# One kernel, two moves in its load queue: the state steps a group earlier, and one scan load behind the output weights

**Profile.** One profiled execution on the slowest core, in us unless ns is written; L12 is line 12 of the kernel. 1 busy time (PEld: TensorE's weight loads), 2 busy tenths in 40 slices (PEclk: granted clock), 3 DMA queues, 4 the chain that ended last, 5 costly groups with the idle time before them and its releaser, 6 DMA issues.

```text
span 1372.4 us, 24856 instructions
## 1 busy us (share of the span) xinstructions
PE 1276.9 (93%) x9696; PEld 1111.7 (81%) x9696; DVE 916.6 (67%) x1336; ACT 706.2 (51%) x1025; POOL 310.5 (23%) x304
## 2 busy tenths in 40 slices
PE   4899999999998999943999999999999999999992
PEld 4789999888887888832898889888898888888881
DVE  5345122251377555587888898888888898888976
ACT  5335321101145444314766677667766777666762
POOL 1032222010032232022123313132222313133040
PEclk9999999999999999975999999999999999999996
DMA  7113165314148765119799999999999999999994
GB/s 255 47 39 113 45 208 170 122 60 122 62 131 261 206 199 175 52 77 315 271 336 311 307 317 321 330 306 315 318 331 315 298 316 328 331 309 307 296 363 190
DMA packets 242030, 314.74 MB, mean 229 GB/s; under 512 B 16096, under 2 KB 206048, under 8 KB 241968
## 3 DMA queue, kind: packets, MB, share of 16 engines
q1 hardware_dynamic: 226576, 268.54, 59.4%
q0 software_dynamic: 15392, 45.36, 11.2%
HBM read 274.41 MB, written 39.44 MB: 229 GB/s over the span
## 4 chain that ended last, share of the span: by engine, by line
PE 89%; DVE 6%; DMA 2%; ACT 1%; issue 1%; SPq 0%; POOL 0%; DVEq 0%; ACTq 0%; POOLq 0%
PE psum L1851 25%; PE psum L1928 22%; PE psum L1935 10%; PE psum L1951 8%; PE psum L1743 7%; PE psum L1969 4%; PE psum L1960 4%; PE psum L1921 1%; PE psum L1789 1%; PE psum L1790 1%; PE psum L1776 1%; PE psum L1762 1%; DMA woraw<-in_w_out_dram 1%; PE psum L1724 1%; PE psum L1699 1%
## 5 line engine op out<-in xcount | busy, mean ns | idle before, releaser
L1602 DVE TENSOR_TENSOR elo<-eraw,ehi 128x2048 bf16<-128x2048 f32 x192 | 433.1, 2282 | 1.0 <-POOLq L761 1.0
L1055 ACT ACTIVATE ehi<-eraw 128x2048 fp32r<-128x2048 f32 x192 | 362.3, 1902 | 47.0 <-DMA eraw<-in_w_gate_dram 26.2
L1928 PE MATMUL psum<-xc,ehi 128*128 128x320 f32 x2048 | 332.4, 314 | 1.9 <-DVE xc L1607 1.9
L1928 PEld LDWEIGHTS psum<-xc,ehi 128*128 128x128 f32 x2048 | 304.2, 189 | 3.5 <-DVE xc L1607 2.3
L1935 PE MATMUL psum<-xb,elo 128*128 128x160 bf16 x2048 | 164.6, 234 | 0.0
L1615 DVE TENSOR_REDUCE gu<-psum 128x320 f32<-128x640 f32 x128 | 105.0, 820 | 85.1 <-PE psum L1935 84.9
L1935 PEld LDWEIGHTS psum<-xb,elo 128*128 128x128 bf16 x2048 | 139.3, 98 | 13.2 <-issue 0.2
L1851 PE MATMUL psum<-hn_hi,whi 128*128 128x512 f32 (+1 forms) x384 | 138.1, 360 | 5.8 <-DVE wlo L1179 5.8
L1851 PE MATMUL psum<-hn_lo,whi 128*128 128x512 f32 (+1 forms) x384 | 136.6, 356 | 0.0
L1851 PE MATMUL psum<-hn_hi,wlo 128*128 128x512 f32 (+1 forms) x384 | 136.5, 355 | 0.0
L1951 PE MATMUL psum<-ehi,hc 128*128 128x512 f32 x512 | 132.6, 406 | 0.0
(11 more groups left out here) (251 smaller groups left out, 1971.6 us busy)
## 6 DMA issues: line engine op xcount, KB each, us to landing
eraw<-in_w_gate_dram SPq DMA_DIRECT2D x64, 1024.0 KB, 9.6
eraw<-in_w_up_dram SPq DMA_DIRECT2D x64, 1024.0 KB, 9.9
eraw<-in_w_down_dram SPq DMA_DIRECT2D x64, 1024.0 KB, 13.9
wraw<-in_w_in_dram SPq DMA_DIRECT2D x12, 1024.0 KB, 7.6
negm<-negm_d SPq DMA_DIRECT2D x10, 512.0 KB, 7.4
acc_d<-x POOLq DMA_DIRECT2D x10, 512.0 KB, 5.4
tok_d<-tk POOLq DMA_DIRECT2D x10, 512.0 KB, 2.9
v<-v_d SPq DMA_DIRECT2D x18, 256.0 KB, 4.0
```

The source lines that it names most:

```text
L1055: act.activation(f["ehi"][:, j % RING, :], f["eraw"][:, raw_slot(s, j), :], ACT.Copy).then_inc(S["ehi"], 1)
L1602: dve.tensor_tensor(f["elo"][:, j % RING, :], f["eraw"][:, raw_slot(s, j), :], f["ehi"][:, j % RING, :].bitcast(F32), ALU.subtract).then_i ...
L1928: pe.matmul(o[:, 0:2 * NC], hi[:, k, c], x[:, k, :, :].rearrange("p a t -> p (a t)"), start=(k == 0), stop=False, skip_group_check=True)
```

**Old kernel.**

- median of 3 runs: 1373.6 us (1372.49 to 1374.1)
- the profiled execution, its own time: 1374.1 us
- its span: 1372.4 us
- PE busy: 1276.9 us, 93% of the span
- DVE, ACT, POOL busy: 67%, 51%, 23%
- the chain that ended last, PE's share: 89%

**Task.**

```python
hn = rms_norm(x, norm_g)
proj = einsum('bsd,de->bse', hn, w_in)                 # gb, gc, u, q, k, v, o, gates
conv_out = gb * short_conv(gc * u, conv_w)
h_fwd = mlstm_scan(q, k, v, li_f, lf_f)                # chunks of 128 tokens
h_bwd = flip(mlstm_scan(flip(q), flip(k), flip(v), flip(li_b), flip(lf_b)))
# inside mlstm_scan, from chunk to chunk:
#   c_new = decay * c_st + einsum('bhs,bhsk,bhsv->bhkv', w, kc, vc)
#   num = s_mat @ vc + scale_inter * (qc @ c_st)
x = x + concat([conv_out, sigmoid(o) * norm(h_fwd + h_bwd)]) @ w_out
x = x + expert_choice(rms_norm(x, norm2_g))            # router, top-k, 16 SwiGLU experts
y = rms_norm(x, final_g)
```

**Modification.** Three edits. The state steps' places in the list of groups (`KEYS_AT`, and with it `STATE_AT`) begin one group earlier, and the loads of the steps stand one chunk's load earlier in SP's list (`step_after`). In the first step's load, the wait for the stores of k, q and v stands ahead of the eight DMAs of the decays, and not behind them. `load_scan(2)` stands behind the loads of `w_out`, and not ahead of them.

```diff
-    KEYS_AT = [of_chunk[4][5] + 3 * i for i in range(NT - 1)]
+    KEYS_AT = [of_chunk[4][4] + 3 * i for i in range(NT - 1)]
     STATE_AT = [g + 2 for g in KEYS_AT]
...
                     sp.wait_ge(S["colT_ps"], 3)
                     sp.wait_ge(S["rows_out"], 16 * 6)
+                    for q in range(NST):
+                        sp.wait_ge(stg[q], 16 * len([g for g in after_v if stage_no[g] % NST == q]))
                     with nc.allow_non_contiguous_dma(reason="decays by head"):
...
-                    for q in range(NST):
-                        sp.wait_ge(stg[q], 16 * len([g for g in after_v if stage_no[g] % NST == q]))
                 if i >= 2:
                     sp.wait_ge(S["u_ps"], i - 1)
...
-            step_after = [5, 5] + [pgroups[g][0] + 2 for g in STATE_AT[:NT - 3]]
+            step_after = [4, 4] + [pgroups[g][0] + 1 for g in STATE_AT[:NT - 3]]
...
             load_negm(2)
-            load_scan(2)

             sp.wait_ge(S["proj"], NG - 2)
             stored(of_chunk[NCH - 1][1])
             load_mix(0)
             for k in range(4, KD):
                 sp.dma_start(out_raw(k), w_out[0, k * P:(k + 1) * P, :]).then_inc(wo_in[k - 3], 16)
+            load_scan(2)
             sp.wait_ge(S["proj"], NG)
```

**Effect.** The kernel now needs 2.3% more time.

| | before | after |
|---|---|---|
| median | 1373.85 us (4 runs, 1372.49 to 1374.12) | 1405.69 us (4 runs, 1405.41 to 1406.16) |
| ratio | | 1.0234 (95%: 1.0217 to 1.0252) |
| profiled execution, own time | 1374.1 us | 1409.4 us |
| its span | 1372.4 us | 1407.7 us |

The change costs 31.8 us by the medians; 30.3 were forecast. The two profiled executions are 35.3 apart: the one of after is a fifth execution, 3.7 above the median of the four in the table, and that has to be kept in mind wherever sizes are read from it.

A forecast was written before the change was run, and what follows sets the result against it. PE, busy 93% of the span, was taken to bound the kernel, with no waits in the projection. 15.9 + 8.6 + 3.4 + 2.4 = 30.3 us on 1374.1 gave 1404 us; range 1393 to 1413.

The forecast's parts named there:

- PE has no slack in the projection and 11.6 us of cover: Projection, 50 to 400 us: any PE wait lengthens the total; four banks cover 4 x 2.89 = 11.6 us.
- The load of chunk 5: 15.9 us of stop: Start of chunk 4: the load, issued late, delays group 0's eviction, so PE stops 15.9 us before group 4.
- the term of 4.99: SP's list before chunk 5's load: issuing the eight decay loads, now after the wait for stores, takes 4.99 us.
- The load of chunk 6: 8.6: Sums of step 2: `weigh_keys(2)` comes behind the late load's split on DVE, so PE stops 8.6 us.
- Chunks 7 and 8: no stop: Later projection loads: PE has work to cover them, with slack of 5.1 us for chunk 7, 10 for chunk 8.
- The clock: 3.4: Behind the two projection stops: PE's lower granted clock costs 1.7 us each, 3.4 together.
- The bound of 2.8 a stop: Projection stops: the low clock behind each costs PE at most some 2.8 us.
- `load_scan(2)`: 2.4: Scan: queued behind `w_out`, it makes `scores(2)` 6.1 us late; 3.7 is given back, 2.4 lost.
- my bound of 4.1: Scan: upper bound in us on the loss from moving `load_scan(2)`, if the stop also costs the clock once.
- my sentence that later loads do not delay these rows: `w_out` loads before the scan: ring order puts `load_scan(2)` wholly behind them, leaving their landing, last at 415.79, undelayed.
- The shift on its own is worth nothing: Projection: moving keys and sums one group earlier changes neither number nor length, so gains nothing on PE alone.
- the sum of 30.3: Whole kernel: two projection stops, clock loss and scan loss, 15.9 + 8.6 + 3.4 + 2.4 = 30.3 us slower.

The follow-up runs named there:

- undo_decays: The changed kernel with the wait for the stores of k, q and v put back behind the eight loads of the decays: 1401.61 us (1.0202).
- weigh_first: The changed kernel with `weigh_keys(2)` put ahead of `split_low(6)` in DVE's list: 1397.58 us (1.0169).
- shift_only: The kernel before with only `KEYS_AT` (and so `STATE_AT`) one group earlier, loads left in place: 1377.01 us over 10 runs (1.0018).
- after_again: The changed kernel run once more, unchanged, on one chip with the repeat that has `load_scan(2)` put back: 1406.31 us.
- undo_scan: The changed kernel with `load_scan(2)` put back ahead of the `w_out` loads: 1404.04 us (1.0219).
- undo_scan_2: The changed kernel with `load_scan(2)` put back ahead of the `w_out` loads, run again beside the unchanged changed kernel: 1403.96 us.
- scan_only: The kernel before with only `load_scan(2)` moved behind the `w_out` loads: 1379.32 us (1.0035).
- filler: The changed kernel with 100 unread matmuls of 256 columns on PE in the first stop, ahead of group 4: 1465.78 us (1.0660).

**Why the prediction was right, and where it was not.**

1. *PE has no slack in the projection and 11.6 us of cover.* Right: PE finished group 3 and stopped at 178.3 (its stretch began 0.6 later here), where 177.8 was forecast.
2. *The load of chunk 5: 15.9 us of stop.* Measured 4.0 + 11.6 = 15.6. The landing was 8.7 for the 8.0 of the earlier trace rows, and the stretch itself began 0.6 later, which takes most of that back; the rest fits to a few tenths. undo_decays shows the term of 4.99 by itself.
   Against the transfer time on the Trainium skill's page "DMA: Bandwidth & Descriptors" (section "Bandwidth"), 6.15 for 1 MB, the trace of after decides for the slower one with 8.7 and 8.6. The Trainium skill's figure is the busy time of the DMA engines for a load issued from GpSimd, and mine runs from SP's issue to the landing, so they need not agree. Over the traces with these two loads behind other loads the landings are 6.7 to 9.2; where nothing is in front, the kernel before has 5.4.
3. *The load of chunk 6: 8.6.* Measured 9.0. The mechanism, a late load and DVE's order together, is shown by weigh_first and shift_only.
4. *Chunks 7 and 8: no stop.* Right in after; no further row in PE's waits.
5. *The clock: 3.4.* Mis-sized, too small. From the rows of after, 8.47 - 5.78 = 2.7 behind the first stop and (1.99 - 1.03) + (4.48 - 3.07) = 2.4 behind the second: 5.1. The keys inside the first stop add 0.7 (1.12 for 0.44), which I had counted at the full clock: 5.8 in all. I took the price of the stop of 5.8 us in the earlier trace rows. The bound of 2.8 a stop did not hold, 3.4 at the first with the keys; it was read from the five busy microseconds of the earlier trace rows, and the row ahead of them was busy at 0.50 too:

```profile
640.00:645.00 5.00, 2.93 (x12) 2.56 (x13) 2.87 (x4) 4.58 (x6) 1.26 (x3) 0.50 1.10 348
```

   The price is not set by the length of the stop alone. Behind the first stop, two groups took 8.47 (after), 7.92 (after_again), 7.56 (undo_scan), 8.68 (undo_scan_2) and 7.54 (weigh_first), 1.8 to 2.9 lost, where PE's two waits add up to 14.7 to 15.6. Why one pays more than another is open. The sum of the stretch in after comes out: 15.6 + 0.7 + 9.0 + 5.1 = 30.4, measured 30.5.
6. *`load_scan(2)`: 2.4.* Mis-sized in the trace, 4.5, beyond my bound of 4.1; by the medians 1.7 to 5.3. The wait was 7.4 for the 6.1 that I had. I had `load_scan(2)` down 14.8 after the first `w_out` load goes out (419.5 - 404.68); in after it was 16.2 (451.98 - 435.80), 1.4 more. Half of the 1.4 is that the `w_out` rows do not land undisturbed, as I had assumed they would: the last is taken up by ACT 11.1, 10.8 and 11.0 after that issue where `load_scan(2)` stands ahead (before, undo_scan, undo_scan_2), and 11.8, 13.1 and 11.9 where it stands behind (after, after_again, scan_only). So my sentence that later loads do not delay these rows is not borne out.

```profile
447.56 1.15 ACT L958 ACTIVATE woh<-woraw,hgc 128x1024 fp32r<-128x1024 f32 x1 [0.98 <-DMA woraw<-in_w_out_dram]
```

   I had also left out of the 2.4 what the wait does to the clock: `scores(2)` took 2.08 (0.89 for the other tiles in the same chain) and the 48 matmuls behind it 12.20, where at the 0.232 each of the later tiles they are 11.1. 7.4 + 1.2 + 1.1 - 3.7 given back = 6.0, measured 5.9. Some 1.4 comes back in the next stretch, where the kernel before had its own stop of 3.7 and a low clock behind it.
7. *The shift on its own is worth nothing.* Wrong, though it did not show in the sum: shift_only has a stop of 1.5 and 1377.0 us. I had looked at PE's work and at the loads, and not at how long the split and the weighing take from the end of a chunk. In the changed kernel the same keys and sums make the second stop, so this one lies inside it.
8. *The median.* 1404 for 1405.7. Against the trace of after the sum of 30.3 was 4.7 too small (30.5 + 4.5 = 35.0): 1.7 and 2.1 of it are terms 5 and 6, 0.7 the keys. That trace is of an execution 3.7 above the median, and the trace of after_again of one 2.4 above its own. What the executions near the median did not lose, no trace shows, so that the total came within 1.7 us is in part luck.

**What to carry to other kernels.**

In an in-order queue that issues the loads of two streams, a load with a late wait delays everything behind it: before moving one ahead, count from the moment its wait ends, with every DMA issued in between (0.6 us each here, so eight small ones were 5 us), to the instruction that needs the load behind it, and compare with what the consumer can do meanwhile. The loads in front are not free of those behind either: here the `w_out` rows landed 1 to 2 us later. Do the same count on each engine whose list holds both the preparation of a chunk and a small step that another engine waits for; moving the small step ahead of the preparation (weigh_first) took away a whole stop. And price a stop of TensorE with its slow rows in and behind it: here 2 to 3 us more each, and no fixed amount.

**What the runs showed of the hardware that I had not expected.**

One hundred more matmuls ahead of the scan made the expert loop 58 us longer, though no instruction of the loop was changed. PE's longest wait in filler, and then the queue of instruction loads in after and in filler (packets, MB, share of 16 engines):

```profile
PE psum L1932 <- issue: 43.8, 6, 7.9
```
```profile
q8 instruction: 41, 0.67, 0.2%
```
```profile
q8 instruction: 96, 1.57, 0.5%
```

Six times in the experts, some 97 us apart, PE stood for 6 to 8 us with nothing to wait for in the profile, at the first product of an expert, and had a granted clock of 0.50 behind it (0.50 from 818 to 822 us at the first). The loop has seven turns of two experts, so it jumps back six times. The queue of instruction loads moved 0.90 MB more, and from 700 us to the end it has 65 packets in filler and 11 in after. With 64 more matmuls the packets stay at 41 and the rest of the kernel at 741.8. So, as an inference from these counts, PE's instructions are loaded again at each jump back, from some length or place of the program on; no row shows which instructions a packet carries. That agrees with the Trainium skill, page "Runtime: NRT & Kernel Launch", section "Instruction fetch mechanics": instructions come in blocks of 16 KiB, and a taken branch to a block that isn't held stops the engine until it is fetched. Here 55 packets more are 0.90 MB, 16 KiB each. Where exactly the limit lies for this loop wasn't tried.
